# x by channels in the later token pairs, the row roots among w_pool_out's products, scale and shift on ScalarE: a hybrid pooling and gated-linear-attention layer on eight cores

## The chip, the cores and the metric

One Trainium2 chip, 8 cores. Each core runs the same program on one batch element of 4096 tokens and 1024 channels, with no exchange between cores. The time is the device time of the slowest core in microseconds; the profile is of one execution, and its rows are of core 0, the slowest one there.

## The reference

One layer: RMSNorm with a conditioned scale and shift, one wide projection, causal pooling and chunked gated linear attention side by side, gates, an output projection, a residual and a last RMSNorm.

```python
shift, scale, gate = split(silu(c) @ w_ada + b_ada)
h = rmsnorm(x, g_norm) * (1.0 + scale) + shift
(pv, pg, q, k, v, gg, a_low, mg_pool, mg_gla) = split(h @ w_in)
y_pool = grouped(causal_multiscale_pool(pv)) * pool_scale * silu(pg)
log_a  = log_sigmoid(a_low @ w_alpha_up + b_alpha) / 16.0
y_gla  = rmsnorm(gla_chunked(q, k, v, log_a), g_gla_head) * silu(gg)
merged = sigmoid(mg_pool) * (y_pool @ w_pool_out) + sigmoid(mg_gla) * (y_gla @ w_gla_out)
y = rmsnorm(x + gate * (merged @ w_out), g_final)
```

## The kernel before

A core goes through its tokens in four **pairs**, 0 to 3, of 1024 tokens each (two halves of 512, numbered a). Activations stand with channels on the partitions: `hT[a]` holds h as 8 blocks of 128 channels by 512 tokens. A **product** is eight matmuls of 512 columns that sum into one PSUM bank. Weights come in blocks of 8 x 128 x 512 into five slots; most are float32 in HBM and are cast on the way by DMAs that POOL issues as soon as the block five places before has had its last product, and a few are copies that SP issues.

Within a pair the stages are: alpha (`al`, `up`), v, q, k; then the "dense" list of `middle(p)`, 96 products numbered from 0: gg (0 to 15), pv and pg in turns (16 to 47), mgp (48 to 63), wpo (64 to 79), mgg (80 to 95); then `back(p)`: wgo (w_gla_out) 0 to 15, the second eight in turns with the first eight products of wo (w_out). wo's other eight stand among the next pair's first products. Eight chunk steps of the attention (transposes of k, scores, outputs, state update, norm, transposes of the output) are set every 11 places in the dense list.

The order of all this is written out by hand: `all_stages()` returns one list of keys (stage, pair, index), and each engine walks the same list and does its part of each key. So an engine's queue is in the order of the list, and an instruction that waits holds everything of that engine behind it. `plan_banks` deals PSUM: from gg to mgg the products, score tiles and transposes rotate over four banks (`min(range(8 if wide else 4), ...)`), taking the one used longest ago, and TensorE waits in `taken` until its former contents have been read; in wgo there are eight. Mgp's products are read by ScalarE (a sigmoid into `t1`, L586), wpo's by VectorE (L754), mgg's by ScalarE (L591).

The next pair's x is made ready inside this list. SP issues two row loads (`load_x`, L950 and L951) when POOL has done the last `yp` of w_pg (place 47). `xs` (place 54 + 5s) is the sum of squares of row block s: ScalarE's Square with accumulation (L517) and two small POOL operations for 1 / root. `xm` (56 + 5s) is VectorE's scaling of the row block (L656), after which SP loads row block s + 2 into the same of two buffers (L971). `xb`, in `back`, is eight TensorE transposes of 128 x 128 a step (L396), read by VectorE with scale and shift into `hT` (L668).

```python
at.setdefault(54 + 5 * s, []).append(("xs", p + 1, s))
at.setdefault(56 + 5 * s, []).append(("xm", p + 1, s))
...
elif st == "xs":
    act.wait_ge(x_in[i], 16 * (p + 1))
```

In `back`, w_out's product 0 needs the merge (POOL, L896) of wgo's product 7. In the head (pair 0) x comes by rows into x0, w_ada comes in eight column blocks, each giving shift and scale for 128 channels (`ada`, `mod`), and v's first seven products are built up block by block (`vc`). POOL issues these casts between the roots (`issue_head`).

## Time and profile before

| | |
|---|---|
| median of 3 runs | 1269.73 us (1268.72 to 1270.2) |
| profiled execution, its own time | 1269.9 us |
| its span, core 0 | 1267.7 us |
| spans of the eight cores | 1264.5 to 1267.7 us |
| TensorE busy | 1223.6 us, 97% |
| VectorE, ScalarE, POOL busy | 612.0, 491.2, 351.5 us |
| DMA | 148.56 MB, mean 117 GB/s |

The span runs from the first to the last instruction of the core. Busy times of TensorE are modelled (a 512-column matmul is booked with 379 ns, and one is issued every 216), so idle time between its instructions is what to look for. DMAs issued by POOL are in a software queue and cast; those of SP are in a hardware queue.

### The profile page before, as it was taken

The numbers are of one execution on the slowest core, as the hardware profiler recorded it, in microseconds if no ns is written. First come the engines' busy times: TensorE is split into PE (matmuls) and PEld (weight loads), VectorE is DVE, ScalarE is ACT, GpSimd is POOL, SyncE is SP. The second block draws the span as 40 slices with busy tenths as digits, with TensorE's granted clock in tenths as the row PEclk, the third lists the DMA queues.
The fourth block names the chain that finished last, engine by engine and source line by source line (L and its number), as shares of the span: only waits on it lengthen the run. The fifth ranks groups of instructions, "written<-read, shape, count | busy, mean of one in ns | idle before, by whom it ended". The sixth has DMA issues, their size and how long they took to land.

```text
span 1267.7 us, 22056 instructions; the slowest of 8 cores (1264.5 to 1267.7 us)
## 1 busy us (share of the span) xinstructions
PE 1223.6 (97%) x6564; PEld 598.2 (47%) x6564; DVE 612.0 (48%) x1000; ACT 491.2 (39%) x1051; POOL 351.5 (28%) x529
## 2 busy tenths in 40 slices
PE   1899999999999999999999999999999999999997
PEld 1445554454444455454444454545444445555443
DVE  4453565446573247352565226544457324735136
ACT  3072445342154445534035344544215444542302
POOL 5000344214420045221432015421342004521043
PEclk9899999999999999999999999999999999999999
DMA  9994812796379314752178634454237931383103
GB/s 210 171 201 74 186 36 67 150 199 141 81 189 218 88 34 68 152 131 84 34 174 175 183 68 67 69 149 117 67 71 186 218 76 34 68 183 68 67 1 133
DMA packets 28751, 148.56 MB, mean 117 GB/s; under 512 B 3360, under 2 KB 3616, under 8 KB 17632
## 3 DMA queue, kind: packets, MB, share of 16 engines
q0 software_dynamic: 11376, 78.12, 36.9%
q1 hardware_dynamic: 17264, 69.04, 15.8%
q8 instruction: 60, 0.98, 0.3%
q14 instruction: 51, 0.42, 0.1%
HBM read 204.29 MB, written 20.97 MB: 178 GB/s over the span
## 4 chain that ended last, share of the span: by engine, by line
PE 92%; DMA 4%; issue 1%; DVE 1%; POOL 1%; ACT 0%; SPq 0%; DVEq 0%; POOLq 0%; ACTq 0%
PE ps L371 67%; PE ps L468 9%; PE ps L427 8%; DMA yp<-w_ada 2%; DMA rqk<-x 1%; PE ps L504 1%; PE ps L490 1%; PE ps L492 1%; PE ps L498 1%; DMA rw<-x 1%; PE ps L396 1%; PE ps L445 1%; PE ps L480 1%; PE ps L420 1%; PE ps L474 1%
## 5 line engine op out<-in xcount | busy, mean ns | idle before, releaser
L371 PE MATMUL ps<-hT,slot 128*128 128x512 bf16 x2944 | 652.7, 379 | 1.0 <-ACT rw L577 0.5
L371 PEld LDWEIGHTS ps<-hT,slot 128*128 128x128 bf16 x2944 | 285.5, 98 | 329.0 <-issue 2.6
L822 POOL DMA_DIRECT2D slot<-w_blocks x70 | 42.2, 603 | 405.5 <-PE ps L371 284.5
L468 PE MATMUL ps<-slot,t 128*128 128x512 bf16 x512 | 119.8, 379 | 3.1 <-POOL t L896 3.1
L371 PE MATMUL ps<-sgg,slot 128*128 128x512 bf16 x512 | 117.7, 379 | 0.0
L371 PE MATMUL ps<-yp,slot 128*128 128x512 bf16 x512 | 113.9, 379 | 0.0
L427 PE MATMUL ps<-slot,hT 128*128 128x512 bf16 x456 | 104.9, 379 | 0.0
L896 POOL TENSOR_TENSOR t<-t,tmp 128x512 bf16<-128x512 bf16 x64 | 76.0, 1187 | 100.5 <-DVE tmp L789 100.5
L701 DVE TENSOR_TENSOR rqk<-ps,rw 128x512 bf16<-128x512 f32 x64 | 44.2, 691 | 82.6 <-PE ps L371 56.2
L624 ACT ACTIVATE junkf<-yo 128x1024 bf16<-128x1024 f32 x27 | 28.4, 1052 | 140.9 <-DVE yo L801 134.3
L468 PEld LDWEIGHTS ps<-slot,t 128*128 128x128 bf16 x512 | 49.7, 98 | 64.8 <-issue 5.5
L768 DVE SCALAR_TENSOR_TENSOR G_f<-G_f,decay,ps 128x256 f32<-128x256 f32 x124 | 51.3, 475 | 57.0 <-PE ps L498 57.0
L789 DVE TENSOR_TENSOR tmp<-ps,yp 128x512 f32<-128x512 f32 x64 | 44.2, 691 | 69.5 <-PE ps L371 63.7
L371 PEld LDWEIGHTS ps<-yp,slot 128*128 128x128 bf16 x512 | 49.8, 98 | 56.8
L884 POOL TENSOR_TENSOR yp<-rw 128x512 bf16<-128x512 f32 x64 | 73.5, 1163 | 10.8 <-ACT rw L577 10.4
L759 DVE TENSOR_TENSOR scs<-ps,trimask 128x512 bf16<-128x512 f32 x32 | 22.0, 689 | 111.3 <-PE ps L480 111.3
L371 PEld LDWEIGHTS ps<-sgg,slot 128*128 128x128 bf16 x512 | 49.2, 98 | 55.5
L427 PEld LDWEIGHTS ps<-slot,hT 128*128 128x128 bf16 x456 | 44.0, 98 | 55.3 <-issue 3.4
L754 DVE TENSOR_TENSOR t<-ps,t 128x512 bf16<-128x512 f32 x64 | 44.1, 690 | 48.0 <-PE ps L371 48.0
L591 ACT ACTIVATE yp<-ps 128x512 bf16<-128x512 f32 x64 | 37.8, 594 | 73.6 <-PE ps L371 73.2
L611 ACT ACTIVATE S_bf<-G_f,decay 128x256 bf16<-128x256 f32 x124 | 52.8, 496 | 29.2 <-DVE G_f L768 29.2
L801 DVE TENSOR_TENSOR yo<-ps,yo 128x512 f32<-128x512 f32 x54 | 37.3, 690 | 51.2 <-PE ps L468 42.9
(129 smaller groups left out, 1315.5 us busy)
## 6 DMA issues: line engine op xcount, KB each, us to landing
slot<-w_blocks POOLq DMA_DIRECT2D x70, 1024.0 KB, 11.7
rw<-x SPq DMA_DIRECT2D x29, 512.0 KB, 8.1
yo<-x SPq DMA_DIRECT2D x27, 512.0 KB, 6.0
y<-yo SPq DMA_DIRECT2D x27, 512.0 KB, 4.9
slot<-wscr SPq DMA_DIRECT2D x12, 1024.0 KB, 5.3
rv<-x SPq DMA_DIRECT2D x4, 512.0 KB, 8.3
rqk<-x SPq DMA_DIRECT2D x4, 512.0 KB, 11.7
sgg<-w_ada POOLq DMA_DIRECT2D x4, 512.0 KB, 15.7
```

The costliest lines, as they stand in the source:

```text
L371: m = pe.matmul(bk(key), lhsT=slot[:, k, j * 128:(j + 1) * 128], rhs=rhs3[:, k, :], start=(k == 0), stop=(k == 7))
L427: m = pe.matmul(bk(key), lhsT=hT[s // 4][:, k, (s % 4) * 128:(s % 4 + 1) * 128], rhs=sl[:, k, :], start=(k == 0), stop=(k == 7))
L468: m = pe.matmul(bk(key), lhsT=t1[s // 4][:, k, (s % 4) * 128:(s % 4 + 1) * 128], rhs=sl[:, k, :], start=(k == 0), stop=(k == 7))
L591: act.activation(out=ypool[a][:, j, :], in_=bk(key), func=AF.Sigmoid).then_inc(S["mgg_sb"], 1)
L611: m = act.activation(out=S_bf[:, h, :], in_=G_f[:, h, :], func=AF.Copy, scale=decay[:, p % 2, h, i:i + 1])
L701: dve.tensor_tensor(out=(qd if st == "q" else kinv)[:, i, :], in0=bk(key), in1=edge[m % 4], op=ALU.mult).then_inc(S[st + "_sb"], 1)
L754: dve.tensor_tensor(out=t1[a][:, j, :], in0=bk(key), in1=t1[a][:, j, :], op=ALU.mult).then_inc(S["wpo_sb"], 1)
L768: m = dve.scalar_tensor_tensor(out=G_f[:, h, :], in0=G_f[:, h, :], scalar=decay[:, pp % 2, h, pi:pi + 1], in1=pD[:, h * 256:(h + 1) * 256] ...
L789: dve.tensor_tensor(out=tmp[q % 3][:, :], in0=bk(key), in1=ypool[a][:, j, :], op=ALU.mult).then_inc(S["wgo_sb"], 1)
L822: pool.dma_start(out=slots[num[(p, b)] % NSLOT][:, :, :].rearrange("p k n -> p (k n)"), in_=wb_d[WROW[b]]).then_inc(slot_in["cast", num[(p ...
L884: pool.tensor_tensor(out=ypool[a][:, j, :], in0=pl[i % 3], in1=spg[i % 4], op=ALU.mult).then_inc(S["yp"], 1)
L896: pool.tensor_tensor(out=t1[a][:, j, :], in0=t1[a][:, j, :], in1=tmp[tmp_no[key] % 3][:, :], op=ALU.add).then_inc(S["mrg"], 1)
```

## The change

The next pair's x is loaded twice in pairs 1 to 3: by rows as before, for the sum of squares alone, and by channels from a second input `x_t` that holds x transposed (float32, 512 KB a load, 24 loads in all). The eight roots of a half are put on a diagonal (`xd`: bf16 high and low parts, VectorE), spread over all partitions by two matmuls with a matrix of ones (`rb`, TensorE, copied out by ScalarE), and multiplied with x by channels (`xr`, VectorE); ScalarE writes scale and shift into `hT` (`xc`). The transposes, row scalings and their evacuations go. Row blocks are summed at places 51 + 3s, and each frees its buffer by that sum. In `back` w_out's first eight products each stand one product later. In the head three of POOL's casts are issued between the roots and the rest after the last root, and from column 4 on a column's v products stand before the next column. At the very end one scaling of an output row moves ahead.

```diff
@@ -93,8 +93,12 @@
         for s in range(8):
-            at.setdefault(54 + 5 * s, []).append(("xs", p + 1, s))
-            at.setdefault(56 + 5 * s, []).append(("xm", p + 1, s))
+            at.setdefault(51 + 3 * s, []).append(("xs", p + 1, s))
+            at.setdefault((62 if s < 4 else 69) + s, []).append(("xd", p + 1, s))
+        for a in range(2):
+            at.setdefault(72 + 6 * a, []).append(("rb", p + 1, a))
+        for k in range(8):
+            at.setdefault((80, 81, 85, 86, 87, 88, 91, 92)[k], []).append(("xr", p + 1, k))
     out = []
@@ -108,14 +112,12 @@
             out.append(("wog", 0, 8 + j))
-        if p + 1 < NP and j % 2:
-            out.append(("xb", p + 1, j // 2))
+        if p + 1 < NP:
+            out.append(("xc", p + 1, j))
     first = [g for s in range(4) for g in rows_out(p, s)]
     for i in range(8):
-        out += [("wgo", p, 8 + i)] + first[i]
-        if p + 1 < NP and i % 2:
-            out.append(("xb", p + 1, 4 + i // 2))
-    return out
+        out += [("wgo", p, 8 + i)] + (first[i - 1] if i else [])
+    return out + first[7]
@@ -126,8 +128,8 @@
     for j in range(8):
-        out += [("ada", 0, j), ("mod", 0, j)] + ([("vc", 0, j - 1)] if j else [])
-    out += [("vc", 0, 7)] + [("v", 0, i) for i in range(NACC)]
+        out += [("ada", 0, j), ("mod", 0, j)] + ([("vc", 0, j - 1)] if 0 < j <= 4 else []) + ([("vc", 0, j)] if j >= 4 else [])
+    out += [("v", 0, i) for i in range(NACC)]
     rest = []
@@ -137,6 +139,8 @@
         rest = [g for s in range(4, 8) for g in rows_out(p, s)] + [[("fs", p, 7), ("fy", p, 6)], [("fy", p, 7)]]
+    rest[-4].append(("fy", NP - 1, 5))
+    rest[-3].remove(("fy", NP - 1, 5))
     rest[-2] = [("fy", NP - 1, 6), ("fs", NP - 1, 7)]
@@ -181,6 +185,7 @@
     x_d = din("x", [NTOK, D])
+    xt_d = din("x_t", [NP, 8, 128, 2 * T])
     cols_d = din("cols", [128, 36])
@@ -298,13 +304,19 @@
         rows = [yo[m % NYO][:, :] if m < 8 * NP - 5 else view(r_w, 4096 * (m - 8 * NP + 5), (D,), F32) for m in range(8 * NP)]
+        xch = [view(r_w, (16384, 20480, 16384, 20480, 0, 4096, 0, 4096)[k], (2 * T,), F32) for k in range(8)]
+        xraw = [view(r_w, 8192 + 2048 * k, (2, T), BF16) for k in range(8)]
+        xrb = [tmp[a][:, :] for a in range(2)]
+        dhi, dlo = (tmp[2][:, 256 * q:256 * (q + 1)].bitcast(BF16).rearrange("p (a b) -> p a b", a=4) for q in range(2))
         ps_bc, bg_bc = yo[0], yo[2]
...
         names = ["cols_in", "bc_in", "wal_in", "wup_in", "wal_sb", "wup_sb", "wg_in", "pool_set", "dve_set", "dve_zero", "sc", "scb", "colsum",
-                 "x_sq", "x_var", "x_rs", "x_xn", "adac", "mod", "ln", "scan", "dec", "edge",
+                 "x_sq", "x_var", "x_rs", "x_xn", "x_hi", "x_lo", "x_raw", "adac", "mod", "ln", "scan", "dec", "edge",
                  "h_in", "h_out", "l_out", "wsum", "fix", "psw", "pl", "yp", "v_act", "g_up", "s_bf", "sq", "var", "rs", "on",
@@ -395,6 +410,10 @@
                     m.then_inc(S["xb_ps"], 1)
+                elif st == "rb":
+                    pe.wait_ge(S["x_lo"], 8 * (p - 1) + 4 * i + 4)
+                    pe.matmul(bk(key), lhsT=ones[:, :], rhs=dhi.rearrange("p a b -> p (a b)"), start=True, stop=False)
+                    pe.matmul(bk(key), lhsT=ones[:, :], rhs=dlo.rearrange("p a b -> p (a b)"), start=False, stop=True).then_inc(S["rb_ps"], 1)
                 elif st == "ada":
@@ -404,7 +423,7 @@
                     if p:
-                        pe.wait_ge(S["xb_sb"], 8 * p + 4 * i + 4)
+                        pe.wait_ge(S["xb_sb"], 8 * p + 8)
                     else:
@@ -514,16 +533,33 @@
                     act.wait_ge(x_in[i], 16 * (p + 1))
-                    act.activation(out=xn[i], in_=xt[i % 2] if p else x0[i], func=AF.Square, accum_out=xss[:, i:i + 1]).then_inc(S["x_sq"], 1)
+                    if p and i:
+                        act.wait_ge(S["x_sq"], n - 1)
+                    elif p:
+                        act.wait_ge(S["f_sq"], 8 * (p - 1))
+                    act.activation(out=junkf[:, :] if p else xn[i], in_=xt[i % 2] if p else x0[i], func=AF.Square, accum_out=xss[:, i:i + 1]).then_inc(S["x_sq"], 1)
+                elif st == "rb":
+                    act.wait_ge(S["rb_ps"], n - 2)
+                    act.wait_ge(S["mrg"], 16 * (p - 1))
+                    if p == 1:
+                        act.wait_ge(S["ga_ps"], 2)
+                    act.copy(out=xrb[i], in_=bk(key)).then_inc(S["rb_sb"], 1)
+                elif st == "xc":
+                    act.wait_ge(S["x_raw"], n - 8)
+                    act.wait_ge(S["mgg_ps"], 16 * p)
+                    for a in range(2):
+                        m = act.activation(out=hT[a][:, i, :], in_=xraw[i][:, a, :], func=AF.Identity, scale=g1c[:, i:i + 1], bias=shc[:, i:i + 1])
+                    m.then_inc(S["xb_sb"], 1)
                 elif st == "al":
...
                     if p:
-                        act.wait_ge(S["xb_ps"], 8 * p + 8)
+                        act.wait_ge(S["xb_sb"], 8 * p + 8)
                     act.copy(out=alT[i], in_=bk(key)).then_inc(S["al_sb"], 1)
...
                     act.wait_ge(S["up_ps"], n)
-                    act.wait_ge(S["xb_ps"], 8 * p + 8)
+                    if p:
+                        act.wait_ge(S["xb_sb"], 8 * p + 8)
                     act.activation(out=gcum[a][:, h, :], in_=bk(key), func=AF.Exp, scale=-1.0, bias=cols[:, 32 + h:33 + h]).then_inc(S["up_sb"], 1)
@@ -616,6 +652,7 @@
                 elif st == "fs":
+                    act.wait_ge(S["x_sq"], 8 * min(p + 2, NP))
                     act.wait_ge(S["wo_sb"], 2 * n)
@@ -653,20 +690,29 @@
                     dve.wait_ge(S["x_rs"], n)
-                    dve.tensor_scalar(out=xn[i], in0=xt[i % 2] if p else x0[i], scalar1=xrs[:, i:i + 1], scalar2=None, op0=ALU.mult).then_inc(S["x_xn"], 1)
+                    dve.tensor_scalar(out=xn[i], in0=x0[i], scalar1=xrs[:, i:i + 1], scalar2=None, op0=ALU.mult).then_inc(S["x_xn"], 1)
                 elif st == "xb" and p == 0:
...
                     dve.tensor_copy(out=hT[a][:, 2 * kp:2 * kp + 2, :], in_=bk(key).bitcast(BF16).rearrange("p (k t) -> p k t", k=2)).then_inc(S["xb_sb"], 1)
-                elif st == "xb":
-                    a, kp = divmod(i, 4)
-                    dve.wait_ge(S["xb_ps"], n)
-                    dve.wait_ge(S["mgg_ps"], 16 * p)
-                    pT = bk(key).bitcast(BF16).rearrange("p (k t) -> p k t", k=2)
-                    for kk in range(2):
-                        k = 2 * kp + kk
-                        m = dve.tensor_scalar(out=hT[a][:, k, :], in0=pT[:, kk, :], scalar1=g1c[:, k:k + 1], scalar2=shc[:, k:k + 1], op0=ALU.mult, op1=ALU.add)
-                    m.then_inc(S["xb_sb"], 1)
+                elif st == "xd":
+                    dve.wait_ge(S["x_rs"], n)
+                    dve.wait_ge(S["mrg"], 16 * (p - 1))
+                    if i == 4 or (i == 0 and p > 1):
+                        dve.wait_ge(S["rb_ps"], 2 * (p - 1) + i // 4)
+                    dve.tensor_scalar(out=dhi[:, i % 4, :], in0=ident[:, :], scalar1=xrs[:, i:i + 1], scalar2=None, op0=ALU.mult).then_inc(S["x_hi"], 1)
+                    dve.wait_ge(S["x_hi"], n - 8)
+                    dve.scalar_tensor_tensor(out=dlo[:, i % 4, :], in0=ident[:, :], scalar=xrs[:, i:i + 1], in1=dhi[:, i % 4, :], op0=ALU.mult, op1=ALU.subtract).then_inc(S["x_lo"], 1)
+                elif st == "xr":
+                    dve.wait_ge(xc_in[i], 16 * p)
+                    dve.wait_ge(S["rb_sb"], 2 * p)
+                    if p > 1:
+                        dve.wait_ge(S["xb_sb"], 8 * p)
+                    if i > 3:
+                        dve.wait_ge(S["x_raw"], 8 * (p - 1) + 4)
+                    for a in range(2):
+                        m = dve.tensor_tensor(out=xraw[i][:, a, :], in0=xch[i][:, a * T:(a + 1) * T], in1=xrb[a], op=ALU.mult)
+                    m.then_inc(S["x_raw"], 1)
                 elif st == "ada":
@@ -785,6 +831,8 @@
                     dve.wait_ge(S["mgg_sb"], 16 * p + 2 * j + a + 1)
+                    if i == 0 and p + 1 < NP:
+                        dve.wait_ge(S["x_raw"], 8 * p + 8)
                     tmp_free(dve, key)
@@ -851,8 +900,10 @@
                         issue_head(3)
-                    elif p == 0 and i > 2:
-                        issue_head(3)
+                    elif p == 0 and i in (3, 4):
+                        issue_head(1)
+                    elif p == 0 and i == 7:
+                        issue_head(len(head))
                 elif st == "hin":
@@ -924,6 +975,9 @@
+            def load_channels(p, k):
+                sp.dma_start(out=xch[k], in_=xt_d[p, k]).then_inc(xc_in[k], 16)
             sp.dma_start(out=cols[:, :], in_=cols_d).then_inc(S["cols_in"], 16)
@@ -947,8 +1001,11 @@
                     sp.wait_ge(S["h_out"], 8 * p + 8)
+                    sp.wait_ge(S["l_out"], 6 * p + 6)
                     load_x(p + 1, 0)
                     load_x(p + 1, 1)
+                    load_channels(p + 1, 0)
+                    load_channels(p + 1, 1)
                 elif st == "yp" and i == 15:
@@ -966,9 +1023,15 @@
                     sp.dma_start(out=scr[2 + cb], in_=slots[num[(0, f"wo{cb}")] % NSLOT][:, :, :].rearrange("p k n -> p (k n)")).then_inc(wo_out[cb], 16)
-                elif st == "xm" and p and i + 2 < 8:
-                    sp.wait_ge(S["x_xn"], n)
-                    load_x(p, i + 2)
+                elif st == "xs" and p:
+                    sp.wait_ge(S["x_sq"], n)
+                    if i + 2 < 8:
+                        load_x(p, i + 2)
+                    else:
+                        load_channels(p, i - 2)
+                elif st == "xr" and i in (0, 1, 4, 5):
+                    sp.wait_ge(S["x_raw"], n - 8)
+                    load_channels(p, i + 2)
                 elif st == "fy":
```

ScalarE, pair 1, mgp's sigmoids (L586 before, L622 now) up to its second sum of squares of the next x (L517, L540; `x_in0` and `x_in1` are the landings of row blocks 0 and 1). Before:

```order
L577 ACTIVATE rw<-ps 128x512 [waits pg_ps,yp] x2
L586 ACTIVATE t1<-ps 128x512 [waits mgp_ps,wo_ps] x4
L596 COPY ktok0<-ps 128x512 [waits kt_ps,d_ps]
L586 ACTIVATE t1<-ps 128x512 [waits mgp_ps,wo_ps] x2
L604 ACTIVATE on0,ssq<-ps 128x256 [waits o_ps,ot_ps,var]
L604 ACTIVATE on0,ssq<-ps 128x256 x3
L611 ACTIVATE S_bf<-G_f,decay 128x256 [waits g_up,dec]
L611 ACTIVATE S_bf<-G_f,decay 128x256 x3
L517 ACTIVATE rw,xss<-rw 128x1024 [waits x_in0]
L586 ACTIVATE t1<-ps 128x512 [waits mgp_ps,wo_ps] x5
L517 ACTIVATE rw,xss<-rw 128x1024 [waits x_in1]
```

And with the change:

```order
L613 ACTIVATE rw<-ps 128x512 [waits pg_ps,yp] x2
L622 ACTIVATE t1<-ps 128x512 [waits mgp_ps,wo_ps] x3
L540 ACTIVATE junkf,xss<-rw 128x1024 [waits x_in0,f_sq]
L622 ACTIVATE t1<-ps 128x512 [waits mgp_ps,wo_ps]
L632 COPY ktok0<-ps 128x512 [waits kt_ps,d_ps]
L622 ACTIVATE t1<-ps 128x512 [waits mgp_ps,wo_ps] x2
L640 ACTIVATE on0,ssq<-ps 128x256 [waits o_ps,ot_ps,var]
L640 ACTIVATE on0,ssq<-ps 128x256 x3
L647 ACTIVATE S_bf<-G_f,decay 128x256 [waits g_up,dec]
L647 ACTIVATE S_bf<-G_f,decay 128x256 x3
L540 ACTIVATE junkf,xss<-rw 128x1024 [waits x_in1,x_sq]
L622 ACTIVATE t1<-ps 128x512 [waits mgp_ps,wo_ps] x3
```

The first sum of squares moved from behind six sigmoids and the chunk's state scales to behind three sigmoids; the second moved to where the first stood.

TensorE, end of pair 1's w_gla_out (L371 before, L386 now) and start of w_out (L468, L487). Before, with the transposes of x (L396):

```order
L371 MATMUL ps<-sgg,slot4 128x512 x16
L396 MATMUL ps<-ident,rw 128x128 x8
L371 MATMUL ps<-sgg,slot4 128x512 x16
L396 MATMUL ps<-ident,rw 128x128 x8
L371 MATMUL ps<-sgg,slot3 128x512 x8
L468 MATMUL ps<-slot0,t1 128x512 x8
L371 MATMUL ps<-sgg,slot3 128x512 x8
L468 MATMUL ps<-slot1,t1 128x512 x8
```

And with the change:

```order
L386 MATMUL ps<-sgg,slot3 128x512 x32
L386 MATMUL ps<-sgg,slot4 128x512 x32
L386 MATMUL ps<-sgg,slot3 128x512 x16
L487 MATMUL ps<-slot0,t1 128x512 x8
L386 MATMUL ps<-sgg,slot3 128x512 x8
L487 MATMUL ps<-slot1,t1 128x512 x8
```

No transposes stand among the products, and two products instead of one stand between the eighth product of w_gla_out and w_out's first.

## Rows read from the trace of the kernel before

**Rows 1.** The page: the chain that ended last, share of the span.
```profile
PE 92%; DMA 4%; issue 1%; DVE 1%; POOL 1%; ACT 0%; SPq 0%; DVEq 0%; POOLq 0%; ACTq 0%
```
**Rows 2.** TensorE by stretch: from:to, length, busy (instructions), clock, DMA share, GB/s.
```profile
36.00:39.30 3.30, 2.91 (x7) 0.50 1.02 169
...
60.00:1200.00 1140.00, 1137.13 (x6036) 1.00 0.53 117
```
**Rows 3.** The chain in order of time, end of pair 1: start, length, what.
```profile
604.35 0.45 PE ps L396 x8
604.79 3.45 PE ps L371 x16
...
616.06 0.03 issue
...
618.60 1.46 PE ps L468 x6
```
**Rows 4.** Timeline of TensorE: start, length, instruction, idle before; pairs 0, 1, 1, 2.
```profile
211.00 3.62 PE L371 MATMUL ps<-hT,slot 128*128 128x512 bf16 x16
...
515.84 3.62 PE L371 MATMUL ps<-hT,slot 128*128 128x512 bf16 x16
...
528.07 3.61 PE L371 MATMUL ps<-hT,slot 128*128 128x512 bf16 x16 [0.39 <-ACT t L586]
...
817.43 3.62 PE L371 MATMUL ps<-hT,slot 128*128 128x512 bf16 x16
```
**Rows 5.** The page's groups: w_out's products, busy, mean ns, idle before.
```profile
L468 PE MATMUL ps<-slot,t 128*128 128x512 bf16 x512 | 119.8, 379 | 3.1 <-POOL t L896 3.1
```
**Rows 6.** The head: the chain's longest piece, and TensorE's timeline behind it.
```profile
21.49 30.75 DMA yp<-w_ada
...
52.88 4.87 PE L382 MATMUL ps<-slot,hT 128*128 128x512 bf16 x14
```
**Rows 7.** Timeline of VectorE at the end: the last two scalings of whole rows.
```profile
1260.31 2.47 DVE L813 SCALAR_TENSOR_TENSOR rw<-rw,rsy,gfin_bc 128x1024 f32<-128x1024 f32 x2
```
**Rows 8.** The page's groups: a ScalarE operation of 128 x 512.
```profile
L591 ACT ACTIVATE yp<-ps 128x512 bf16<-128x512 f32 x64 | 37.8, 594 | 73.6 <-PE ps L371 73.2
```
**Rows 9.** Timeline of SP's queue: the first loads of x in pairs 0, 1, 2.
```profile
211.01 19.44 SPq L925 DMA_DIRECT2D rw<-x  x4
...
514.22 52.46 SPq L925 DMA_DIRECT2D rw<-x  x7
...
815.46 31.75 SPq L925 DMA_DIRECT2D rw<-x  x5
```
**Rows 10.** DMA issues at 211.0, 514.2, 815.5 us: size, us to landing.
```profile
rw<-x SPq DMA_DIRECT2D x1, 512.0 KB, 4.5
...
rw<-x SPq DMA_DIRECT2D x1, 512.0 KB, 11.9
...
rw<-x SPq DMA_DIRECT2D x1, 512.0 KB, 11.7
```
**Rows 11.** Timeline of ScalarE in pair 1: x's first sum of squares, sigmoids behind it.
```profile
526.18 1.06 ACT L517 ACTIVATE rw<-rw 128x1024 bf16<-128x1024 f32 x1 [1.65 <-DMA rw<-x]
...
527.24 2.04 ACT L586 ACTIVATE t<-ps 128x512 bf16<-128x512 f32 x4
```
**Rows 12.** ScalarE, pair 0; DMAs at 222, 222.7, 529.3 us; TensorE's scores, pairs 0, 1.
```profile
219.60 1.04 ACT L517 ACTIVATE rw<-rw 128x1024 bf16<-128x1024 f32 x1
...
slot<-w_blocks POOLq DMA_DIRECT2D x2, 1024.0 KB, 16.1
rw<-x SPq DMA_DIRECT2D x1, 512.0 KB, 13.7
...
rw<-x SPq DMA_DIRECT2D x1, 512.0 KB, 10.2
...
233.70 0.39 PE L480 MATMUL ps<-rqk 128*128 128x128 bf16 x4
...
537.37 0.39 PE L480 MATMUL ps<-rqk 128*128 128x128 bf16 x4
```

More of the change, by code:

```diff
@@ L27 @@
 COPIES = ("pv0", "pv1", "wo0", "wo1")
-PER = dict(xb=8, al=2, up=8, v=16, q=8, k=8, gg=16, pv=16, pg=16, mgp=16, wpo=16, mgg=16, wgo=16, wo=16,
+PER = dict(xb=8, rb=2, al=2, up=8, v=16, q=8, k=8, gg=16, pv=16, pg=16, mgp=16, wpo=16, mgg=16, wgo=16, wo=16,
            kt=8, sc=8, ot=8, o=8, d=8, fold=16, ga=2, ada=8)
@@ L239, in build_nc @@
         ident = sb("ident", [128, 128], BF16)
+        ones = sb("ones", [128, 128], BF16)
         trimask = sb("trimask", [128, 128], BF16)
@@ L321, in build_nc @@
         x_in = [es.enter_context(nc.semaphore(f"x_in{j}")) for j in range(8)]
+        xc_in = [es.enter_context(nc.semaphore(f"xc_in{j}")) for j in range(8)]
         r_in = [es.enter_context(nc.semaphore(f"r_in{j}")) for j in range(NYO + 5)]
@@ L351, in taken @@
                     eng.wait_ge(S["g_up"], n_of(old))
+                elif old[0] == "rb":
+                    eng.wait_ge(S["rb_sb"], n_of(old) - 2)
                 elif old[0] != "v":
@@ L424, in _ @@
                     if p:
-                        pe.wait_ge(S["xb_sb"], 8 * p + 4 * (s // 4) + 4)
+                        pe.wait_ge(S["xb_sb"], 8 * p + 8)
                     for k in range(8):
@@ L819, in _ @@
             pool.memset(to, 1.0).then_inc(S["pool_set"], 1)
+            pool.memset(ones[:, :], 1.0)
             def cast(p, b):
@@ L1029, in make_in_maps @@
         m["x"] = f(inputs["x"][b])
+        m["x_t"] = f(m["x"].reshape(NP, 2 * T, 8, 128).transpose(0, 2, 3, 1))
         m["cols"] = f(np.concatenate([col(f(inputs["c"][b]))] + rest, axis=1))
```

## The prediction

> **What bounds the kernel now.** The span of the profiled execution is 1267.7 us; its own time is 1269.9 us, 2.2 more, and the median of the runs shown is 1269.73, so 0.2 is taken off at the end. About 0.2% (2.5 us) is what a measurement of this kernel can tell from no change. I read the chain first: TensorE holds 92% of it [rows 1]. Then the table by stretch: from 60 to 1200 us TensorE is busy 1137.1 of 1140 us at full clock [rows 2]. So outside the head a microsecond counts only if TensorE stops issuing or issues less, and every wait of another engine is free until TensorE needs what stands behind it. The third reading is what stands behind such waits at each place to which the change moves work: there I need ScalarE's queue, the PSUM banks and the landings of x.
>
> **What TensorE no longer does.** 24 groups of eight transposes go (eight in each of three pairs), 0.45 us each on the chain [rows 3]: 10.7 us. In their place come 12 matmuls of 512 columns. Sixteen such matmuls stand there with 3.45 us [rows 3], so a product of eight takes 1.73 and the 12 take 2.6. Net 8.1 us less.
>
> **w_out a product later.** TensorE sits idle 3.1 us ahead of w_out's products, for POOL's merge of the product just made [rows 5]; there are five such places (one in each pair, one more at the end of the last), and from start to start each costs 0.16 more than the idle figure, because a matmul is booked at 379 ns and issued every 216. That is 3.9 us. The chain from the end of w_gla_out's product 7 to w_out's first is 2.5 us (616.06 to 618.60) [rows 3]; before, one product of 1.73 covered it, now two, 3.45. All 3.9 go.
>
> **Head.** Before and after, the last column of w_ada lands at 52.2 us (21.49 + 30.75) [rows 6]: the casts are in one queue, and issuing the last ones some 3 us later only shortens a wait in it. After the landing TensorE did 14 matmuls in 4.87 us [rows 6] where 3.0 would do at full clock. Seven of them now come before it, but the other seven wait about 1.9 us for VectorE. I take 0.5 us of gain, between a loss of 1.5 (seven matmuls at half clock behind that wait) and a gain of 1.5 (at full clock).
>
> **Tail.** VectorE's two last long scalings take 2.47 us together after w_out's end [rows 7]. One moves ahead of the last evacuation, but its root is ready only then, so it delays that evacuation by most of what it frees. I take 0.2, between 0 and 1.2 (the whole of one). Gains together: 8.1 + 3.9 + 0.5 + 0.2 = 12.7 us.
>
> **What costs nothing, and its cover.** Sixteen scale-and-shift operations a pair go to ScalarE; the nearest row is 594 ns [rows 8], so 9.5 us, in eight products of 13.8 us in which ScalarE has nothing else, and alpha's first use is 14 products later. VectorE swaps eight row scalings and sixteen block evacuations for sixteen multiplications and sixteen small diagonals, about even, at mgg, where it had only the attention steps. The 12.6 MB more of x (24 loads) are on SP's queue. If a load by channels is late, VectorE waits in mgg, and w_gla_out has eight banks to run into.
>
> **The sum of squares moves three products forward.** This is the term that decides. Two loads of x go out when w_pg's last product is through POOL: at 211.01, 514.22 and 815.46 us in the three pairs [rows 9]. Nothing in the change makes that earlier; two loads by channels are only put behind them. The first row's sum of squares stood behind sigmoid mgp 5; now it stands behind mgp 2, ahead of mgp 3 (the order of ScalarE above). The load landed after 4.5, 11.9 and 11.7 us [rows 10]. Already before, ScalarE stood 1.65 us for it at 526.18, and TensorE lost 0.55 by that (0.39 idle, and the 0.16 that the booking hides), starting again at 528.07 [rows 4, 11].
>
> Now mgp 3's sigmoid is behind that wait. During mgp four banks rotate, and with the transposes and scores between, mgp 5 takes mgp 3's bank. From the landing to TensorE's restart the same steps as at 526.12 to 528.07 are needed, sum, sigmoid, signal: 1.95 us [rows 4, 11]. Mgp 5 is due one product behind mgp 4, whose starts are 211.00, 515.84 and 817.43 [rows 4]. So:
> - pair 0: 211.01 + 4.5 + 1.95 = 217.46, due 212.73: 4.7 us;
> - pair 1: 528.07, due 517.57: 10.5, less the 0.55 already lost: 9.9 us;
> - pair 2: 815.46 + 11.7 + 1.95 = 829.11, due 819.16: 9.9 us.
> Together 24.6 us (rounded once), in which TensorE stands still.
>
> **The clock after the stops.** After idle stretches in the head TensorE ran at a granted 0.50 for 3.3 us, the level of 1.2 GHz instead of 2.4 [rows 2]; half of that, 1.7 us, is lost. The row for no loss is the 0.55 us stop of pair 1. The new stops of 5 to 10 us are like those of the head: 3 x 1.7 = 5.1 us, with 0 as the other end. The Trainium skill (TensorE: Matmul & The Clock Gate, HAM oscillation) says that an engine that waits on DMAs between bursts starts each burst cold; by that rule too the 5.1 are paid, and by the 0.55 us row alone the sum would be 5.1 less.
>
> **The fourth row.** Row 3 of x can be loaded only when row 1 has been summed, and must be summed ahead of mgp 12's sigmoid, whose bank the next scores need. In pair 0 row 1 takes the place that row 0 had behind the state scale, and everything stands 4.7 + 1.7 = 6.4 us later, so at 219.60 + 6.4 = 226.0 [rows 12]; its sum ends at 227.2, and the load goes out behind two casts that TensorE has just released. Beside two casts of 16.1 us such a load took 13.7, and beside the single cast of pair 1 it took 10.2 [rows 12]. So it lands at 241.0, TensorE goes on at 243.0, and the scores were due at 233.70 + 6.4 = 240.1: 2.9 us. In pairs 1 and 2, with one cast: issue 537.5, landing 547.7, restart 549.7, due 537.37 + 9.9 + 1.7 = 549.0: 0.7 us each. Together 4.3, between 0 (loads of 4.5 us) and 13 (such a wait of 2.9 in each pair and a second one in two of them). By the Trainium skill (DMA: Bandwidth & Descriptors, Queues, rings and completion order) the DMA engines take the queues in turn, packet by packet, so a load should not wait for a cast's end; by that rule this term would be near 0, and the rows stand against it.
>
> **Sum.** 1267.7 - 12.7 + 24.6 + 5.1 + 4.3 = 1289.0 us of span; with 2.2 it is 1291.2, and against the median 1291.0.
>
> **Rivals.**
> 1. Only the first wait counts: no clock loss, later rows in time. 1267.7 - 12.7 + 24.6 + 2.0 = 1281.6 us; with x after 10.2 us in pairs 1 and 2, as in rows 12, and the head's upper gain it is 1277.4. For it: full clock in all of 60 to 1200 us in spite of short stops. Against: rows 2 and 12. Chance 0.17.
> 2. Loads pile up: the waits of the fourth row reach their upper end and VectorE's diagonals wait too, 1291.0 + 8.7 for the first and some 4 (one wait of 2.9 and one of 0.7 to 1) for the second, up to 1304 us. Chance 0.12.
> 3. Faster: x lands clear of the casts. Landing after 4.5 us in all pairs gives waits of 4.7, 2.6 and 2.8, 10.1 us, less than the 12.7 gained: 1267.7 - 12.7 + 10.1 + 2.0 = 1267.1 us. If ScalarE finds x there at once, it is 1257.0. The point from which it decides: a mean landing near 5.3 us, with no clock loss and no late fourth row. For it: pair 0's 4.5 us. Against: 11.9 and 11.7 in the same place, and casts that the change does not move in pairs 1 and 2. Chance 0.09, of which 0.01 is within 0.2%.
>
> **Numbers.** My forecast has 0.62, with 1284 to 1298 as its own range. The predicted time is 1291.0. Low reaches to rival 1's lower end, 1277; high takes most of rival 2, 1303; what lies outside is rival 3 and rival 2's end, under 2 in 10. Faster 0.08, same 0.01, slower 0.91.
>
> **What would show it.** Right: in the profile after, ScalarE waits for the DMA of x by some 11 us twice and 5 us once right behind mgp 2's sigmoid; TensorE's products have idle of about 4.7, 10 and 10 us with ScalarE's sigmoid as releaser, followed by a granted clock of 0.5; no idle for POOL ahead of w_out; 64 transposes of x instead of 256. Wrong: x landing within 5 us of its issue in pairs 1 and 2, or no TensorE idle behind the sigmoids; then the time is below 1270 and the bank argument or the landing was the error. If the stops are there at full clock, only the 5.1 fall.

## The result, and the profile after

The changed kernel takes 1289.16 us (median of 4 executions, 1288.63 to 1289.68), against 1269.57 for the kernel before in the same session: a ratio of 1.0157, with a 95% interval of 1.0145 to 1.017. The profiled execution took 1289.68 us with a span of 1288.1, 20.4 more than the span before; its rows are of core 6, the slowest there. In the comparisons below the ratios leave disturbed executions out while the times in us are medians of all executions, so differences go by the ratios where the two disagree, and each set of kernels has its own runs of the kernel before beside it.

The page of the changed kernel, first the chain's shares, then the groups of products: line, engine, operation, tiles and count, then busy time and mean ns, then idle before it and what ended it.

```profile
PE 81%; DMA 8%; DVE 4%; issue 3%; POOL 2%; ACT 1%; DVEq 0%; POOLq 0%; SPq 0%; ACTq 0%
...
L386 PE MATMUL ps<-hT,slot 128*128 128x512 bf16 x2874 | 646.7, 381 | 29.8 <-ACT t L622 24.5
...
L487 PE MATMUL ps<-slot,t 128*128 128x512 bf16 x507 | 118.1, 379 | 1.3 <-POOL t L947 1.1
```

TensorE's share of the chain fell from 92% [rows 1] to 81%, and DMAs took part of its place. The products that were never kept waiting for long now have 24.5 us of idle that the sigmoid of mgp ends (t, line 622). The w_out products (L468 before, L487 now) wait 1.1 us for POOL where they waited 3.1 [rows 5].

Three places hold all of the 24.5 us. The timeline of TensorE, one row from each of pairs 0, 1 and 2 (start, length, instruction, idle before and its releaser):

```profile
215.23 3.57 PE L386 MATMUL ps<-hT,slot 128*128 128x512 bf16 x8 [3.79 <-ACT t L622]
...
533.43 3.57 PE L386 MATMUL ps<-hT,slot 128*128 128x512 bf16 x8 [10.77 <-ACT t L622]
...
843.59 3.57 PE L386 MATMUL ps<-hT,slot 128*128 128x512 bf16 x8 [9.92 <-ACT t L622]
```

These are mgp's product 5, eight matmuls. They wait for a bank; the bank waits for a sigmoid; the timeline of ScalarE in pair 1 shows what the sigmoid stood behind:

```profile
518.91 0.60 ACT L622 ACTIVATE t<-ps 128x512 bf16<-128x512 f32 x1 [1.13 <-PE ps L386]
531.54 1.06 ACT L540 ACTIVATE junkf<-rw 128x1024 bf16<-128x1024 f32 x1 [12.04 <-DMA rw<-x]
532.51 0.19 ACT L540 ACTIVATION_READ_ACCUMULATOR junkf<-rw 128x1 f32 x1
532.60 0.58 ACT L622 ACTIVATE t<-ps 128x512 bf16<-128x512 f32 x1
```

ScalarE finishes one sigmoid at 519.5, stands 12.04 us for the first row of x, sums its squares, and only then does the next sigmoid (532.60). TensorE restarts 0.83 us after that sigmoid starts. The row had been asked for at 519.15, as soon as w_pg was through, by the timeline of SP's queue, and the DMA view gives the time from issue to landing at the starts of the three pairs' loads (209.63, 519.15, 830.08):

```profile
209.63 1.43 SPq L976 DMA_DIRECT2D rw<-x  x2
...
519.15 0.87 SPq L976 DMA_DIRECT2D rw<-x  x2
...
830.08 0.99 SPq L976 DMA_DIRECT2D rw<-x  x2
```

```profile
rw<-x SPq DMA_DIRECT2D x1, 512.0 KB, 12.3
...
rw<-x SPq DMA_DIRECT2D x1, 512.0 KB, 11.5
```

12.3 and 11.5 us, against 11.9 and 11.7 before [rows 10]: the landing did not get slower, the work that waits for it was put closer to the issue. In pair 0 the first row took 3.6 us.

The clock behind the stops, from the table by stretch (from:to, length, busy and count, granted clock, DMA share, GB/s), in pairs 0, 1 and 2:

```profile
215.20:219.00 3.80, 3.77 (x10) 0.50 1.00 326
219.00:221.00 2.00, 2.00 (x12) 0.58 0.32 107
528.00:533.40 5.40, 0.00 (x0) 0.50 0.91 272
533.40:537.00 3.60, 3.57 (x9) 0.50 0.75 291
537.00:538.50 1.50, 1.50 (x10) 0.63 0.01 3
538.50:540.00 1.50, 1.45 (x9) 1.00 0.00 0
843.60:847.00 3.40, 3.40 (x9) 0.50 0.75 264
847.00:848.80 1.80, 1.80 (x10) 0.52 0.00 0
848.80:850.00 1.20, 1.15 (x9) 1.00 0.00 0
```

The clock is at 0.50 (1.2 GHz) by the end of the stop, stays there for the first product, and is back at 1.00 (2.4 GHz) after some 5 us; 0.58, 0.63 and 0.52 are means of rows within which it rose. What that costs is length times the clock that is missing: 3.60 x 0.50 + 1.50 x 0.37 = 2.4 us in pair 1, 3.40 x 0.50 + 1.80 x 0.48 = 2.6 in pair 2, and 2.7 in pair 0 (3.8 us at 0.50 and 2.0 at 0.58): 7.7 together.

Three smaller stops stand in pair 0 alone, none of them in later pairs:

```profile
263.09 0.38 PE L499 MATMUL ps<-rqk 128*128 128x128 bf16 x4 [0.71 <-ACT tmp L546]
...
297.89 3.61 PE L386 MATMUL ps<-hT,slot 128*128 128x512 bf16 x16 [1.01 <-ACT yp L627]
...
325.46 1.89 PE L487 MATMUL ps<-slot,t 128*128 128x512 bf16 x8 [1.05 <-POOL t L947]
```

The first follows a row of x for which ScalarE waited 9.48 us. The second begins with VectorE, which waits for x by channels ahead of its multiplications in mgg (timeline of VectorE):

```profile
288.86 1.29 DVE L714 TENSOR_TENSOR rw<-rw,tmp 128x512 bf16<-128x512 f32 x2 [2.77 <-DMA rw<-x_t]
292.41 1.29 DVE L714 TENSOR_TENSOR rw<-rw,tmp 128x512 bf16<-128x512 f32 x2 [2.26 <-DMA rw<-x_t]
293.62 1.65 DVE L814 SCALAR_TENSOR_TENSOR G_f<-G_f,decay,ps 128x256 f32<-128x256 f32 x4
```

Its state update at 293.62 comes late, ScalarE waits 4.10 us for that (its state scaling at 295.42), and mgg's next sigmoids behind it free TensorE's bank 1.01 us late. Pair 0 is also the only one in which VectorE has the sixteen multiplications of weights by the gate (line 842), so it is still behind when w_out wants its merge, and the third stop follows.

**Where the 20.4 us came from.** The issue of each pair's first row marks the stages: 211.01, 514.22, 815.46 before [rows 9], 209.63, 519.15, 830.08 now.

- Head, to the first mark: -1.4 us on these two cores. It is no gain of the change: core 0 was the latest of the kernel before, and in the mean over all eight cores the mark stands at 209.5 us before and at 209.7 now.
- Pair 0's stage: +6.3 measured. Stop 3.79 and the 0.16 that booking hides, clock 2.7, the two small stops 1.7 + 0.3, w_out's wait 0.4 more than its fifth of rows 5, eight transpose groups gone for four matmuls -2.7: +6.3.
- Pair 1's: +9.7 measured. 10.77 + 0.16 less the 0.55 of before, clock 2.4, transposes -2.7, w_out -0.8: +9.3.
- Pair 2's to the end: +5.8 measured. 9.92 + 0.16, clock 2.6, transposes -2.7, three places of w_out -2.3: +7.7. Of the 1.9 us between, the last rows' scalings hold 1.1 (e8, below); 0.8 stay unaccounted for.

### The profile page after: what moved, and what is told of

Its sections match the earlier page's. It is cut to its first block, busy times and chain, and to the rows that moved or that the text cites. A ratio compares the mean times of both kernels' runs of the same rounds, so it can differ in the third digit from the quotient of the medians.

```text
span 1288.1 us, 21860 instructions; the slowest of 8 cores (1276.3 to 1288.1 us)
## 1 busy us (share of the span) xinstructions
PE 1215.8 (94%) x6267; PEld 590.8 (46%) x6384; DVE 617.7 (48%) x1024; ACT 528.4 (41%) x1105; POOL 343.7 (27%) x530
## 4 chain that ended last, share of the span: by engine, by line
PE 81%; DMA 8%; DVE 4%; issue 3%; POOL 2%; ACT 1%; DVEq 0%; POOLq 0%; SPq 0%; ACTq 0%
PE ps L386 58%; PE ps L487 8%; PE ps L446 8%; DMA rw<-x 4%; DMA rw<-x_t 2%; DMA yp<-w_ada 2%; DVE rw L785 1%; PE ps L509 1%; PE ps L511 1%; PE ps L517 1%; PE ps L523 1%; POOL t L947 1%; DMA rv<-x 1%; PE ps L397 1%; POOL yp L935 1%
## 5 line engine op out<-in xcount | busy, mean ns | idle before, releaser
L386 PE MATMUL ps<-hT,slot 128*128 128x512 bf16 x2874 | 646.7, 381 | 29.8 <-ACT t L622 24.5
L386 PEld LDWEIGHTS ps<-hT,slot 128*128 128x128 bf16 x2944 | 286.2, 98 | 357.7 <-issue 33.8
L487 PE MATMUL ps<-slot,t 128*128 128x512 bf16 x507 | 118.1, 379 | 1.3 <-POOL t L947 1.1
L386 PE MATMUL ps<-sgg,slot 128*128 128x512 bf16 x500 | 114.4, 379 | 0.6
L386 PE MATMUL ps<-yp,slot 128*128 128x512 bf16 x500 | 112.5, 379 | 0.6
L487 PEld LDWEIGHTS ps<-slot,t 128*128 128x128 bf16 x512 | 50.0, 98 | 61.7 <-issue 1.5
L386 PEld LDWEIGHTS ps<-sgg,slot 128*128 128x128 bf16 x512 | 50.1, 98 | 60.4
L935 POOL TENSOR_TENSOR yp<-rw 128x512 bf16<-128x512 f32 x64 | 73.7, 1167 | 11.2 <-ACT rw L613 10.8
L386 PEld LDWEIGHTS ps<-yp,slot 128*128 128x128 bf16 x512 | 49.8, 98 | 56.9
L613 ACT ACTIVATE rw<-ps 128x512 bf16<-128x512 f32 x64 | 38.1, 595 | 56.7 <-PE ps L386 53.9
## 6 DMA issues: line engine op xcount, KB each, us to landing
rqk<-x SPq DMA_DIRECT2D x4, 512.0 KB, 11.5
```

The source lines that it names most:

```text
L386: m = pe.matmul(bk(key), lhsT=slot[:, k, j * 128:(j + 1) * 128], rhs=rhs3[:, k, :], start=(k == 0), stop=(k == 7))
L487: m = pe.matmul(bk(key), lhsT=t1[s // 4][:, k, (s % 4) * 128:(s % 4 + 1) * 128], rhs=sl[:, k, :], start=(k == 0), stop=(k == 7))
L613: act.activation(out=spg[i % 4], in_=bk(key), func=AF.Silu).then_inc(S["pg_sb"], 1)
L935: pool.tensor_tensor(out=ypool[a][:, j, :], in0=pl[i % 3], in1=spg[i % 4], op=ALU.mult).then_inc(S["yp"], 1)
```

## The experiments

The main theory: the sum of squares in ScalarE's queue, now at mgp 2, ahead of a row that can land only 11 to 12 us later. The rivals: the extra 12.6 MB of x by channels slow the loads, or the other parts of the change cost something.

### e1: the sums where they were

```diff
-            at.setdefault(51 + 3 * s, []).append(("xs", p + 1, s))
+            at.setdefault(54 + 3 * s, []).append(("xs", p + 1, s))
```

> The change with its sums of squares at places 54 + 3s instead of 51 + 3s, nothing else. Theory (the first sum, three products too early, stops TensorE in three pairs and each stop costs a cold restart): the stops of 24.5 us and some 5 us of half clock go, a wait of 0 to 1 us a pair stays as before the change; 1257 to 1261 us. Rival (the 12.6 MB more of x by channels delay x and the weights wherever the sums stand): over 1275 us.

Measured: 1260.12 us, ratio 0.9924 (0.9906 to 0.9943). 29 us less than the changed kernel (29.6 by the ratios) for one number in the order, and 9.6 less than the kernel before. The loads by channels are still there. TensorE by stretch, and what its main products waited for:

```profile
60.00:1200.00 1140.00, 1135.10 (x5879) 1.00 0.57 128
```

```profile
L386 PE MATMUL ps<-hT,slot 128*128 128x512 bf16 x2944 | 653.0, 379 | 3.3 <-ACT t L622 1.4
```

The waits for the sigmoid went from 24.5 to 1.4 us, and the clock is whole. ScalarE still waits for rows of x in pair 1 (9.4 us over three of them), but it comes to the first one three sigmoids and the state scales later and stands 2.46 us for it instead of 12.04; TensorE meanwhile has the banks of those sigmoids and runs four products, from 518.88 us, before it stops for 1.20.

### e5: the sums one product later still

`(55, 57, 60, 63, 66, 69, 72, 75)[s]` in place of `51 + 3 * s`.

> The change with the sums of squares at places 55, 57, 60, 63, 66, 69, 72, 75. Theory: the first sum finds its rows there, so the 1.2 us that e1 still lost in pair 1 go too; 0.5 to 1.5 us less than e1's 1260.1: 1258.6 to 1259.6 us. Rival (the second sum, two places behind, now comes too close and holds mgp's sigmoids): 1260 us or more.

Measured: 1261.03 us, ratio 0.9927 (0.9913 to 0.994). No different from e1, so the gain of 0.5 to 1.5 us did not come. The stop of 1.20 us in pair 1 is gone from its trace, but ScalarE still stands 1.37 us for the row, and pair 0 has stops of 0.41, 1.51 and 1.78 us where e1's slowest core had 1.27 and 1.26. It is the base of e6, e7, e8 and e11.

### e2: the sums forward in the kernel before

```diff
-            at.setdefault(54 + 5 * s, []).append(("xs", p + 1, s))
+            at.setdefault(51 + 5 * s, []).append(("xs", p + 1, s))
```

> The kernel before with its sums of squares at 51 + 5s instead of 54 + 5s, the row scalings where they were. Theory: the same three stops without any load by channels, 24.6 us, and 5 us of half clock: 1296 to 1300 us. Rival (the stops need the loads by channels): under 1275 us.

Measured: ratio 1.028 (1.0261 to 1.0299), the profiled execution 1304.44 us. That is a loss of 35 us with no load by channels in the kernel at all, so the rival of the extra traffic isn't needed for the stops. TensorE's timeline:

```profile
216.81 3.57 PE L371 MATMUL ps<-hT,slot 128*128 128x512 bf16 x8 [5.39 <-ACT t L586]
...
245.44 3.27 PE L371 MATMUL ps<-hT,slot 128*128 128x512 bf16 x8 [5.25 <-ACT t L586]
...
540.50 3.57 PE L371 MATMUL ps<-hT,slot 128*128 128x512 bf16 x8 [9.87 <-ACT t L586]
...
853.13 3.21 PE L371 MATMUL ps<-hT,slot 128*128 128x512 bf16 x8 [9.12 <-ACT t L586]
```

The same three stops, 5.39, 9.87 and 9.12 us, and a fourth that I hadn't expected at 245.44 us, 5.25 us with a low clock behind it (0.57 from 245.0 to 248.8), which is what lies above my figure.

### e4: the stops filled with idle matmuls

The changed kernel, with TensorE multiplying into a bank that nobody reads while it would wait, so that it is not idle when the sigmoid comes:

```diff
+                if st == "mgp" and i == 5 and p + 1 < NP:
+                    pe.wait_ge(S["g_up"], 8 * p + 4)
+                    for _r in range(16 if p == 0 else 40):
+                        pe.matmul(PS[:, 6 * 512:7 * 512], lhsT=hT[0][:, 0, 0:128], rhs=hT[0][:, 1, :], start=True, stop=True)
```

> The change with idle matmuls put into the stops (16 in pair 0, 40 in pairs 1 and 2, 512 columns each, into a bank that the state update has been read from, their result unused), ahead of the product that waits. Theory: the stops last as long, but the granted clock stays at 1.00 behind them; 3 to 5 us less than the change, 1284 to 1286 us. Rival (the low clock costs nothing since other waits take its place): within 1 us of the change, 1289 us.

Measured: 1285.25 us, ratio 1.012 (1.0105 to 1.0136): by the ratios 4.7 us less than the changed kernel, with an interval of about 2 us, and 3.9 by the medians. The rows of x did not arrive sooner: in the mean over eight cores the three first landings sum up to 24.4 us, against 24.3, while the spans are 3.6 us shorter. The table by stretch behind the fillers in pairs 1 and 2, and over the stop in pair 0, then TensorE's timeline there:

```profile
534.50:541.00 6.50, 6.42 (x35) 1.00 0.37 125
841.40:848.00 6.60, 6.53 (x36) 1.00 0.34 99
205.00:222.00 17.00, 14.57 (x70) 0.90 0.87 213
```

```profile
218.37 1.01 PE L386 MATMUL ps<-hT,slot 128*128 128x512 bf16 x2 [2.33 <-ACT t L626]
...
534.53 1.67 PE L386 MATMUL ps<-hT,slot 128*128 128x512 bf16 x7 [0.22 <-ACT t L626]
```

Where the fillers reach to 0.22 us before the real product the clock is 1.00 behind them. In pair 0 sixteen were too few: 2.33 us of idle remained, and the stretch has 0.90. The two filled stops are priced at 2.4 + 2.6 = 5.0 us by the rows, and 3.6 to 4.7 were gained, so within the interval the low clock costs what the rows say; the rival, by which it costs nothing, is out.

### e3 and e6: w_out a product later, by itself and undone

e3 is the kernel before with this part alone (`first[i - 1] if i else []`, and `first[7]` after the last); e6 is e5 without it.

> The kernel before with w_out's first eight products a product later. Theory: the five idle places ahead of w_out go, 3.9 us: 1265.7 us and no idle that POOL ends ahead of w_out. Rival (POOL's merge is late by more than a product, or the transposes and evacuations then crowd VectorE): 1268 us or more.

> e5 with w_out's first products back where they stood before the change. Theory (two products are needed to cover the merge): 4 to 5 us more than e5. Rival (the merge is late only where VectorE also evacuates transposes, so this part is worth nothing here): within 1 us of e5.

Measured: e3 1264.92 us, ratio 0.9964 (0.9952 to 0.9977), 4.6 us less by the ratio. e6 1266.93 us, ratio 0.9972 (0.9961 to 0.9982), 5.9 more than e5 (5.7 by the ratios). The page's group of w_out's products, in e5 and then in e6:

```profile
L487 PE MATMUL ps<-slot,t 128*128 128x512 bf16 x507 | 118.1, 379 | 2.0 <-POOL t L947 1.8
```

```profile
L487 PE MATMUL ps<-slot,t 128*128 128x512 bf16 x503 | 120.6, 382 | 7.4 <-POOL t L947 6.8
```

The wait for POOL is 6.8 us in five places against 1.8 in one: 5.0 more, and four times 0.16, is 5.6. The longest of the five, 3.47 us in pair 0, also has a low clock behind it (0.60 from 321 to 325 us), and four others stand at 0.83. With x by channels VectorE and POOL are later in pair 0, so this part is worth more there than in the kernel before.

### e7 and e8: head and tail undone

e7 is e5 with the head's order and its DMA issues as before, e8 is e5 with the last combination of row scalings as before.

> e5 with the head as before the change (three casts after each root, a column's v products behind the next column). Theory: the last column's landing bounds both, 0.5 to 1.5 us more than e5. Rival (nothing or a loss of up to 1.5 us was made by the head's change): e5's time or less.

> e5 with the last rows' scalings in the old order. Theory: 0.2 us more than e5, between 0 and 1.2; in the profile VectorE's last small combination then ends later against w_out's end. Rival (the early scaling delays the last evacuation by more than it frees): less than e5.

Measured: e7 1260.3 us, ratio 0.9923 (0.991 to 0.9935); e8 1259.83 us, ratio 0.9924 (0.9911 to 0.9937). Beside e5's 0.9927 neither time can be told from none. The traces can tell the tail, though. TensorE's last products in e8 (core 3, span 1259.2 us), then in e5 (core 6, span 1258.9 us):

```profile
1245.64 5.56 PE L485 MATMUL ps<-slot,t 128*128 128x512 bf16 x25
```

```profile
1245.74 6.21 PE L487 MATMUL ps<-slot,t 128*128 128x512 bf16 x28
```

From the end of TensorE's work to the end of the span there are 8.0 us in e8 and 7.0 in e5. All cores agree: 7.9 to 8.4 us in e8 and in the kernel before, 6.9 to 7.1 in e5 and in the changed kernel. So the tail's part is worth 1.1 us, less than the interval of one comparison of times (about 1.6 us each way). In the head the first alpha product starts between 56.2 and 57.7 us on the slowest cores of e1, e5, e7, e9 and of both kernels, with no order among them.

### e9: everything but x by channels

The kernel before with the order of the head, of w_out and of the tail.

> The kernel before with the change's head, its w_out order and its tail, but x by rows, with transposes, as before. Theory (the transposes less the matmuls of ones are worth 8.1 us, less 2.5 us that pair 0 now loses for late loads by channels): 5 to 7 us more than e1 and e5, 1265 to 1267 us. Rival (x by channels earns nothing once the first sum stands right): within 1.5 us of e5, 1260 us.

Measured: 1265.03 us, ratio 0.9971 (0.996 to 0.9983). That is e3's value, and e5's and e8's ratios lie 0.44 to 0.47% below it: x by channels, with its first sum back at its old place or one later, is worth 5.6 to 6.0 us. By the marks of the pairs, in the mean over eight cores, it is 2.7 us in pair 1, 3.0 from pair 2 to the end, and nothing in pair 0 (e5 is 0.2 us longer there), so each pair but the first earns the 2.7 us that the transposes are priced at.

### e10: x by channels issued after the first rows

The changed kernel, with its first two loads by channels sent behind the sums of rows 0 and 1 instead of right behind the first two rows:

```diff
-                    load_channels(p + 1, 0)
-                    load_channels(p + 1, 1)
...
+                        if i < 2:
+                            load_channels(p, i)
```

> The change with its first two loads by channels issued after the first and second sum instead of right behind the first two loads of x. Theory (one queue serves its loads in turn, and casts hold them up): the first rows still take 11 to 12 us in pairs 1 and 2, the time stays within 2 us of 1289. Rival (the loads by channels share the bandwidth with the rows ahead of them and delay them): the first rows land 1 to 3 us earlier, 1282 to 1286 us.

Measured: 1287.71 us, ratio 1.0148 (1.0135 to 1.0162): 1.1 us less by the ratios, which the intervals do not tell from none. TensorE's timeline on the slowest core, 2:

```profile
216.38 3.57 PE L386 MATMUL ps<-hT,slot 128*128 128x512 bf16 x8 [4.24 <-ACT t L622]
326.59 2.94 PE L487 MATMUL ps<-slot,t 128*128 128x512 bf16 x8 [3.29 <-POOL t L947]
534.00 3.57 PE L386 MATMUL ps<-hT,slot 128*128 128x512 bf16 x8 [8.52 <-ACT t L622]
```

The three stops are 4.24, 8.52 and 7.03 us; the same core of the changed kernel has 25.1 in all, 5.3 more. But this is the spread of single cores and not the edit. In pairs 1 and 2 the cast of weights that was under way took 15.3 and 13.5 us here, 17.1 and 15.8 there, and in both kernels the row landed 0.2 to 0.5 us behind it. In the mean over eight cores the first rows of pairs 1 and 2 took 9.5 and 9.0 us, against 10.2 and 9.4 in the changed kernel, and 11.0 and 10.7 in the kernel before, which has no loads by channels. So no part of the landing can be put down to these loads, and the rival, by which the rows land 1 to 3 us earlier, is out. W_out's 3.29 us in pair 0 is no effect of the edit either: this wait lies anywhere between 0 and 3.3 us from core to core, 0.8 in the mean here and 1.0 in the changed kernel.

### e11: the multiplications by channels later

e5 with `(80, 81, 87, 88, 89, 90, 92, 93)` in place of `(80, 81, 85, 86, 87, 88, 91, 92)`, to give the loads time and take the waits of pair 0 away.

> e5 with the multiplications by channels at 80, 81, 87 to 90, 92, 93 instead of 80, 81, 85 to 88, 91, 92, so that the attention's last state update stands ahead of those that wait for loads. Theory: the stop of 1.3 us at mgg in pair 0 goes, but the last multiplications end later and w_out's wait in pair 0 grows by up to 1 us; 0 to 1 us less than e5. Rival (all of it is only moved): e5's time or more.

Measured: 1263.53 us, ratio 0.9936 (0.9922 to 0.9949): no gain beside e5, and a loss of 1 us if anything. The stop at mgg in pair 0 is gone on all eight cores, and w_out's wait there is 2.1 us in the mean, against 1.2 in e5, with a low clock behind it on four of the cores (0.58 from 320 to 324 us on core 3, the slowest). The two waits trade against each other.

e1 and e5 beat both kernels: 9.3 to 9.6 us below the kernel before.

## Why the prediction was right or wrong, step by step

- **The stops.** The step that decided was right in mechanism and place and, as a sum, in size: mgp 5 behind mgp 3's sigmoid behind the row of x, 4.7 + 9.9 + 9.9 = 24.6 us foreseen, 3.79 + 10.77 + 9.92 = 24.5 measured. Pair 0 was 0.9 too high, since the load took 3.6 us for 4.5 [rows 10], and pair 1 0.9 too low; that these cancel is luck, and over the eight cores of the changed kernel the stops sum up to anything from 16.9 to 25.1 us. e1 shows that three places in ScalarE's order make the whole loss, e2 that they do so without the rest of the change; both moved all eight sums, and the rows say that it is the first that counts.
- **The clock.** The mechanism was right, the term too small: 5.1 foreseen, 7.7 measured. I took the 3.3 us of the head's stretch [rows 2] as the time at 0.50. There the row behind it, from 39.3 to 45.0 us, has 0.99 again; behind these stops the clock came back only after 5.1 to 5.8 us, and no run shows why that is longer. e4 shows that it is the idling that costs it: with the gap filled, full clock from the first matmul. The Trainium skill (TensorE: Matmul & The Clock Gate, HAM oscillation) says that bursts between waits on DMAs each start cold, and the stops agree, 0.50 in all three.
- **The fourth row.** Wrong, and the step that failed is the order of the load and the casts. I had row 3's load go out behind the casts of weights and land after 13.7 us in pair 0 and 10.2 in pairs 1 and 2. It went out 0.9 to 1.0 us ahead of them and landed after 3.5, 5.2 and 4.6 us. So the row was there when ScalarE came to it (at 233.88 us in pair 0), TensorE goes through the scores without idle in all pairs, and of the 2.9 + 0.7 + 0.7 us nothing came. What came in its place is a part of the second rival: a late row at pair 0's next scores (0.71 us), VectorE's waits for x by channels in mgg (1.01) and the late merge at w_out (1.05), all in pair 0. They make 2.8 us; that the sum still came out near is luck. Loads behind the casts were as slow as rows 12 had them: in pair 0 row 4 took 14.5 us and row 7 10.6 us, and ScalarE stood 9.48 us for the latter. By the Trainium skill (DMA: Bandwidth & Descriptors, Queues, rings and completion order) the engines serve the queues in turn by packets. The term came out at 0 as that rule would have it, but because the load went out first: landings of 10.6 to 14.5 us behind casts, against 3.5 to 5.2 ahead of them, stand against it as a price for such a load.
- **w_out a product later.** 3.9 us foreseen. In the kernel before it is 4.6 by the ratio (2.9 to 6.1), so the working holds. In the changed kernel four of the five places went and pair 0 kept 1.05 us of idle. The sign "no idle for POOL ahead of w_out" was wrong there: my cover of 3.45 us was TensorE's, and I had VectorE's extra work at mgg as free.
- **Transposes for matmuls.** 8.1 us net on TensorE. The x part as a whole is worth 5.6 to 6.0 (e9 against e5 and e8); the 0.41 and 1.51 us stops that e5 has in pair 0, with w_out's wait of 1.78 there, are where it gives some back. "What costs nothing" held in pairs 1 and 2, which earn 2.7 and 3.0 us, not in pair 0, which earns nothing.
- **Head and tail.** 0.5 foreseen for the head, and none can be told from e7's time or from the first marks of eight cores. 0.2 foreseen for the tail, and 1.1 measured in e8's trace: I had the early scaling delay the last evacuation by most of what it frees, and it frees most of the whole one, 1.27 us.
- **The sum.** In spans 1289.0 was foreseen and 1288.1 measured: clock +2.6, fourth row -4.3, pair 0's small stops +2.8, tail -0.9, and -0.9 for the head of these two cores give 1288.3. The other 0.9 us of the 1.8 between 1291.0 and 1289.16 lie between span and time, where I had 2.0 and 1.1 were measured. So the sum is nearer than its terms, of which three were off by 2.6 to 4.3 us and cancel.

**How a load can land after 12 us.** The first row took 3.6 us in pair 0 and 12.3 and 11.5 in pairs 1 and 2. What goes with that is the casts of weights, 1 MB each, under way on POOL's queue. In pair 1 two of them had been issued, at 511.85 and 513.68 us, and the DMA view has for the second:

```profile
slot<-w_blocks POOLq DMA_DIRECT2D x1, 1024.0 KB, 17.5
```

So the cast landed at 531.18 us and the row at 531.41; in pair 2 it was 841.08 and 841.56. In pair 0 one cast was under way, and it landed at 211.27, 1.6 us after the row was asked for. On each of the eight cores of both kernels the first row of pairs 1 and 2 landed 0.2 to 1.5 us behind the cast under way. Row 3 in pair 0 is the other case, asked for just ahead of two casts (timelines of SP's queue and POOL, then the DMA view):

```profile
225.97 0.33 SPq L976 DMA_DIRECT2D rw<-x  x1
226.90 1.18 POOL L871 DMA_DIRECT2D slot<-w_blocks  x2
```

```profile
rw<-x SPq DMA_DIRECT2D x1, 512.0 KB, 3.5
```

In all three pairs and on all eight cores of the changed kernel this load, 0.9 to 1.0 us ahead of the casts, took 3.5 to 5.2 us, and the next row, behind them, 8.4 to 15.3. No run here moved or removed the casts, so that they set the landing is read from the rows and not tried.

## What to carry to other kernels

A step that waits for a DMA in an in-order queue is priced by what stands behind it and by how many buffers the engine downstream has left at that point: three places forward turned waits that cost 0.55 us or nothing into 24.5 us of stops. When such a load will land depends on what is under way: look whether it is asked for ahead of the big loads of another queue or behind them (3.5 to 5.2 us against 8.4 to 15.3 here). A stop of a TensorE-bound kernel is booked with its cold restart, here another 2.4 to 2.7 us each for stops of 3.8 us and more, and nothing for those of about 1 us. And when a change has several parts, time each alone: here two good ones (4.6 and 5.6 to 6.0 us) were hidden by one wrong number in a table.

## What was not expected of the hardware

- After stops of 3.8 to 10.8 us TensorE's clock was back at 1.00 only after 5.1 to 5.8 us, whatever the stop's length, while stops of 0.7 to 1.1 us cost no clock. Between 2 and 3.5 us both were seen at the same place, w_out in pair 0: behind 3.29 us on core 2 of e10, and behind 3.11 us on core 2 of e5,

```profile
326.60:330.00 3.40, 3.40 (x10) 0.60 0.57 231
```

```profile
320.74:324.10 3.36, 3.36 (x16) 1.00 0.58 237
```

- The same load of 512 KB landed after 8.2 us on core 0 and 12.3 on core 6 in the same execution of the changed kernel (pair 1). The cast of weights ahead of it took 13.0 and 17.5 us there, and the row landed 0.6 and 0.2 us behind it, so the spread between cores is that of the casts. The three stops sum up to 16.9 and 24.5 us on these cores, which is 7.6 of the 11.8 us between their spans, 1276.3 and 1288.1 us.
